# Encoder block: the last tile's convolution ahead of the last low halves, its turn between two projection pieces

### What does this kernel compute?

```python
h = rmsnorm(x, pre_mix_norm[i])
proj = h @ w_in[i]
z, xBC, dtf_raw, dtb_raw, q, k, v, gate_a, gate_b = _split_cols(proj, IN_SIZES)
xBC = jax.nn.silu(depthwise_conv(xBC, conv_w[i], conv_b[i]))      # 5 taps over tokens
xs, Bm, Cm = _split_cols(xBC, (SSD_D_INNER, SSD_GN, SSD_GN))
...
y = bidirectional_ssd(xs, dt_f, dt_b, A_f, A_b, Bm, Cm) + D_skip[i][:, None] * xs
y = rmsnorm(y * jax.nn.silu(z), ssd_norm[i])
y_ssd = y @ w_ssd_proj[i]
y_attn = windowed_gqa(q, k, v, attn_sink[i]) @ w_attn_proj[i]
mix = (jax.nn.sigmoid(gate_a) * y_ssd + jax.nn.sigmoid(gate_b) * y_attn) @ w_out[i]
x = x + rmsnorm(mix, post_mix_norm[i])
h2 = rmsnorm(x, pre_ffn_norm[i])
g, u = _split_cols(h2 @ w_ffn_in[i], (D_FF, D_FF))
f = (jax.nn.silu(g) * u) @ w_ffn_out[i]
x = x + rmsnorm(f, post_ffn_norm[i])
```

### What was edited?

VectorE: of the four low halves that stood ahead of the last tile's convolution, only that of attention piece 4 stays there. Those of pieces 5 and 6 come right behind the convolution, then the decay minimum and the last tile's weighting, then the low half of piece 7, and only then the first four `y_low`. TensorE: the first two turns of `y` stand behind piece 4 where they stood behind piece 3, and the last tile is turned right behind them, ahead of pieces 5 to 7. ScalarE's, GpSimd's and the DMA queues' programs are unchanged.

```diff
                 if i > 1:
-                    for n in soon(i):
+                    for n in soon(i)[:1 if i == STEPS - 1 else None]:
                         lo(n)
                 conv(i)
...
+            lo(PIECE["attn", 5])
+            lo(PIECE["attn", 6])
+            decay_min(PAIRS - 1)
+            turned_out(STEPS - 1)
+            lo(PIECE["attn", 7])
             for t in range(4):
                 y_low(t)
-            decay_min(PAIRS - 1)
             dve.wait_ge(S("piece_done"), NP1)
             dve.wait_ge(S("zg_done"), 4)
             ve.tensor_tensor(halves(y_attn[:]), ps[:, 6:8, :], halves(gate[:, 1, :]), ALU.mult).then_inc(S("y_attn_done"), 1)
-            turned_out(STEPS - 1)
             late_lo(0)
...
-            own_rows(POST[STEPS - 1][:4])
+            own_rows(POST[STEPS - 1][:5])
             turn_y(0)
             turn_y(1)
-            own_rows(POST[STEPS - 1][4:])
             turn(STEPS - 1)
+            own_rows(POST[STEPS - 1][5:])
             state(PAIRS - 1)
```

### Where does the old version spend its time?

The page is one execution under the profiler, slowest core; times in us unless marked ns, Lnnn a source line. Parts: engine busy times, 40 slices in busy tenths (PEclk is TensorE's granted clock), DMA queues, the critical chain, the costliest instruction groups (busy, mean ns, idle before and its releaser), DMA issues.

```text
span 607.4 us, 8523 instructions; the slowest of 8 cores (599.2 to 607.4 us)
## 1 busy us (share of the span) xinstructions
PE 574.6 (95%) x2744; PEld 467.1 (77%) x2744; DVE 473.4 (78%) x597; ACT 341.4 (56%) x401; POOL 101.7 (17%) x89
## 2 busy tenths in 40 slices
PE   5989999999899999999999999999959899999995
PEld 2688887877687788788888788888838666888884
DVE  3988999689868766657697786778697997899883
ACT  3655264653725454453545653676468747787771
POOL 2000001762511041401311501050132000000000
PEclk9889999999999999999999999999979999999998
DMA  8953014735114111131147548446599998999970
GB/s 231 312 180 105 2 69 141 122 122 57 48 16 55 36 37 69 36 36 69 41 140 202 153 159 204 135 152 205 164 312 340 346 262 301 316 337 351 343 252 35
DMA packets 22157, 98.56 MB, mean 162 GB/s; under 512 B 2466, under 2 KB 2786, under 8 KB 16354
## 3 DMA queue, kind: packets, MB, share of 16 engines
q1 hardware_dynamic: 19730, 93.79, 47.5%
q10 hardware_dynamic: 2384, 4.23, 6.5%
HBM read 97.45 MB, written 0.56 MB: 161 GB/s over the span
## 4 chain that ended last, share of the span: by engine, by line
PE 78%; DVE 9%; DMA 5%; issue 4%; ACT 3%; DVEq 0%; SPq 0%; ACTq 0%
PE ps L1296 12%; PE ps L1298 12%; PE ps L1297 12%; PE ps L1304 9%; PE ps L1305 8%; PE ps L1307 8%; DMA lraw<-wp 3%; PE ps L1406 3%; PE ps L1420 2%; PE ps L1526 2%; PE ps L1546 2%; PE ps L1422 1%; DVE xr L895 1%; DVE llo L1171 1%; DVE h_all L903 1%
## 5 line engine op out<-in xcount | busy, mean ns | idle before, releaser
L1296 PE MATMUL ps<-h_all,whi 128*128 128x512 f32 (+1 forms) x336 | 134.0, 399 | 1.4 <-DVE craw L946 1.1
L1298 PE MATMUL ps<-h_all,wlo 128*128 128x512 f32 (+1 forms) x336 | 131.0, 390 | 0.0
L1297 PE MATMUL ps<-h_all,whi 128*128 128x512 f32 (+1 forms) x336 | 130.8, 389 | 0.0
L936 DVE SCALAR_TENSOR_TENSOR cacc<-praw,cols_sb,cacc 128x1024 f32<-128x1024 f32 x80 | 110.5, 1381 | 9.8 <-ACT cacc L571 1.5
L1171 DVE TENSOR_TENSOR llo<-lraw,lhi 128x2048 fp32r<-128x2048 f32 x45 | 101.7, 2303 | 11.6 <-ACT lhi L766 11.3
L917 DVE TENSOR_TENSOR wlo<-wraw,whi 128x1024 fp32r<-128x1024 f32 x76 | 98.0, 1330 | 14.7 <-ACT whi L529 14.5
L529 ACT CAST whi<-wraw 128x1024 fp32r<-128x1024 f32 x76 | 77.8, 1047 | 26.8 <-DMA wraw<-wp 23.2
L766 ACT CAST lhi<-lraw 128x2048 fp32r<-128x2048 f32 x45 | 84.0, 1910 | 6.1 <-DMA lraw<-wp 4.4
L1296 PEld LDWEIGHTS ps<-h_all,whi 128*128 128x128 f32 x336 | 63.6, 189 | 17.7 <-issue 5.9
L1298 PEld LDWEIGHTS ps<-h_all,wlo 128*128 128x128 f32 x336 | 63.6, 189 | 12.8
L1297 PEld LDWEIGHTS ps<-h_all,whi 128*128 128x128 f32 x336 | 63.6, 189 | 11.9
(11 more groups left out here) (234 smaller groups left out, 987.9 us busy)
## 6 DMA issues: line engine op xcount, KB each, us to landing
lraw<-wp SPq DMA_DIRECT2D x45, 1024.0 KB, 11.8
wraw<-wp SPq DMA_DIRECT2D x76, 512.0 KB, 6.1
seg<-cum_d ACTq DMA_DIRECT2D x16, 256.0 KB, 7.6
xr<-xt SPq DMA_DIRECT2D x4, 640.0 KB, 12.8
xr<-xt SPq DMA_DIRECT2D x4, 384.0 KB, 6.4
post<-post SPq DMA_DIRECT2D x2, 512.0 KB, 8.2
x_res<-x_own SPq DMA_DIRECT2D x1, 512.0 KB, 9.0
out<-result SPq DMA_DIRECT2D x2, 256.0 KB, 2.2
```

The source lines that it names most:

```text
L936: ins = ve.scalar_tensor_tensor(dst[:], src[:, :, j:j + CHUNK], w(j), dst[:], ALU.mult, ALU.add)
L1296: te.matmul(dst, wh[:, w], cols_(h_hi, k), start=k == 0, stop=False, skip_group_check=True)
L1297: te.matmul(dst, wh[:, w], cols_(h_lo, k), start=False, stop=False, skip_group_check=True)
L1298: ins = te.matmul(dst, wl[:, w], cols_(h_hi, k), start=False, stop=k == KT - 1, skip_group_check=True)
```

### What were the times without the change?

| | us |
|---|---|
| median of 3 runs | 608.2 (607.28 to 608.38) |
| the profiled execution | 608.97; its slowest core spans 607.4, the eight cores 599.2 to 607.4 |
| TensorE busy | 574.6 (95%) |
| VectorE busy | 473.4 (78%) |
| ScalarE busy | 341.4 (56%) |
| one late piece: low half on VectorE (L1171) | 2.303, x45 |
| one late piece: high half on ScalarE (L766) | 1.910, x45 |
| a late piece, from DMA issue to landing (median) | 11.8 |

### Faster or slower?

Change in run time: -0.48%.

The changed kernel takes 606.16 us (median of 15 runs) beside 608.33 us for the kernel before. The ratio is 0.9952, with a 95% interval of 0.9936 to 0.9968, so the change saves 2.9 us (2.0 to 3.9). Executions in which the cores of one die ran at a lower clock are left out of all ratios but not out of the medians: without its two such runs the changed kernel's median is 605.45 us, and a later repeat of it has one run of eight outside that state and so gives no ratio.

What follows compares the result with a forecast made beforehand. The prediction took a chain through the last tile (convolution, silu, turn, weighting) as the bound: 3.1 us less TensorE idle time, partly given back, leaves 2.3 us, so 608.2 - 2.3 = 605.9 us, range 604.0 to 608.0.

Steps and rivals of the forecast that it cites:

- TensorE would wait 4.2 us for the silu, in place of 5.49 and 1.85 us of waiting: Ahead of the last tile's turn: the convolution's silu ends near 443.6, so TensorE's idle time falls from 7.3 to 4.2 us.
- Pieces 5 to 7 would cover the weighting's wait: Between the last tile's turn and the state: three attention pieces fill TensorE's 1.85 us of waiting for the weighting.
- 4.2 us of idleness would still make the clock fall, and the slow stretch would give some of the gain back: Behind TensorE's idle time: turn, three pieces and state take 8.5 us at full speed, with 4 to 8 us at 1.2 GHz.
- The first late piece would start near 455.5, 2.3 us earlier, and most of it would reach the end: From TensorE's first late piece to the end: start 455.5 instead of 457.89, most of the 2.3 us kept, giving 605.9 us.
- DMA, with four pieces issued later, would keep up: DMA queues: pieces 5 to 8 of the second phase issue some 8 us later; five already queued keep DMA busy.
- 3.1 us of idle time: TensorE before the state: idle time falls from 7.3 to 4.2 us, 3.1 us less.
- 0.8 would be given back: Between the state and the first late piece: of 3.1 us saved, some returns through the slow clock, leaving 2.3 us.

### Why was the prediction right?

The time was forecast as 605.9 us, within 604.0 to 608.0, and faster; it is 606.16 us, and the ratio 0.9952 (0.9936 to 0.9968) of 608.33 us is a gain of 2.9 us where 2.3 were forecast.

**The main cause** is the earlier start of the last tile's convolution. The kernel before cut four low halves ahead of it and started its taps at 442.23 us; the changed one cuts one and starts them at 437.07. With this part alone, the turn left in its old place, the kernel ran at 0.9959 (0.9946 to 0.9972) and, again, at 0.9964 (0.9943 to 0.9985) of the time before, beside 0.9952 for the whole change. With the turn moved alone it ran at 1.0099, 614.03 us: TensorE then idled 9.25 us ahead of the turn. The earlier start works in two ways that these runs don't part fully: TensorE waits less ahead of the last pair's state product, and it spends less time at 1.2 GHz behind its waits.

Step by step. Means are over the eight cores of one profile. "The stage" runs on each core from the turn of the last tile but one to the turn of x1 (the sum behind the first residual), and took 73.92 us before and 70.67 after. It is good to about 1 us only: the kernel with the earlier convolution alone gave 72.35 and 71.09 us in two profiles.

- *TensorE would wait 4.2 us for the silu, in place of 5.49 and 1.85 us of waiting.* It waited 4.62 us on the slowest core; over eight cores, idle time ahead of the state fell from 6.50 to 4.03 us, 2.5 us less where 3.1 were forecast. The turn was to start at 443.6 and started at 443.93. On that core the taps ran later than forecast, 437.07 to 442.52 us where 435.8 to 441.3 was forecast, because the one low half ahead of them took 2.94 us and not 1.3: GpSimd ran beside it. On the three cores where it did not, TensorE waited 3.05 to 3.74 us for the silu.
- *Pieces 5 to 7 would cover the weighting's wait.* They do: no idle time is left before the state's first matmul. But this is worth little. The kernel with the earlier convolution alone keeps a wait of 2.17 us there and is slower than the whole change by too little to be told apart in the times; in the profiles its stage took 71.09 and 72.35 us, the whole change's 70.67 and, on six cores of a second profile, 70.06. Part of what the covered wait gives is taken by a new one: behind the last piece come `y_attn` and the first late low half, 1.23 and 2.28 us on VectorE, and TensorE waits 0.60 us for them, 1.48 on a core with a fast clock.
- *4.2 us of idleness would still make the clock fall, and the slow stretch would give some of the gain back.* This step failed for the kernel as a whole. It holds on the slowest core of the profile, which ran at 0.51 of full speed from 443.93 to 449.85 and had 6.8 us of slow clock, where 4 to 8 were forecast. But on two of the eight cores the clock did not fall at all, and on four it was low for a third as long (a mean of 0.95 where most cores had 0.85 before): over 34 us of this stage the mean granted clock rose from 0.86 to 0.95. At 1.2 GHz as the lower of two levels, 0.86 is 9.8 us of slow clock and 0.95 is 3.4. So the clock added to the gain.

  How much it added is an estimate. With the earlier convolution alone TensorE's idle time hardly fell (6.50 to 6.16 us), and still the slow clock went from 9.8 to 4.7 us and the stage came down 1.6 us. Filler matmuls (whose result nobody reads) in TensorE's wait, three of them in the changed kernel, kept its clock at 1.00 on all cores, and its stage took 69.68 us. For the kernel before at full clock there are two workings. Ten fillers kept its clock up but delayed the turn; with that delay taken off, its stage comes to 70.80 us. With four fillers two cores kept full speed, and by their rows it comes to 71.4. A third count takes the waits as they are: 2.5 us less ahead of the state, 0.7 us more ahead of the first late piece (0.71 on the mean core, none before), which leaves 1.5 us for matmuls that ran faster. So of the 3.25 us that the stage gained, 1.1 to 1.8 are order alone and 1.5 to 2.1 come from the clock. This split is an estimate from one profile of each kernel, and the times don't confirm it: four fillers took 2.0 us off the stage of the kernel before, and 1.0 us (0 to 1.9) off its time. What the times make likely is that the clock isn't the whole cause: with fillers in both kernels the changed one stays ahead, 603.53 to 607.45 us, more than the 0.04 of granted clock between the two profiles leaves room for (2.6 us of slow stretch, which costs at most 1.3).
- *The first late piece would start near 455.5, 2.3 us earlier, and most of it would reach the end.* It started at 455.61, 2.28 us earlier, on the slowest core, and 3.2 us earlier on the mean of the eight. The same 3.2 us were there at the turn of x1 (70.67 against 73.92 us), and both kernels took 102.2 us from there on.
- *DMA, with four pieces issued later, would keep up.* It did: from 443 to 520 us ScalarE, which casts each piece first, waited for no DMA on any core, and cast the fifth to eighth late pieces in one go (7.30 us).

So the sum was near by luck, since its terms were not: forecast were 3.1 us of idle time, of which 0.8 would be given back, most of all to the slow clock; by the third count 2.5 us of idle time went, 0.7 came back as a new wait, and the clock gave 1.5 us where it was to take. What stays open is how the time divides between order and clock, and whether the place of the turn is worth anything above the noise.

### What carries over to other kernels?

Where a long chain (convolution, silu, turn, weighting) waits behind short preparations for work that isn't urgent, count which of them the next stage needs last; here moving three low halves behind the chain's head was worth 0.4%. When work is to cover a wait, see what stands behind that work: here `y_attn` and the first late low half had to follow it, and became the new wait. An idle time of TensorE that is cut from 6.5 to 4.0 us can give more than the difference, as the slow-clock stretch can shrink with it (9.8 to 3.4 us here); read that from all cores, because the slowest one of a single profile may be the exception. And when work is taken away ahead of a chain, look at what other engines do at that moment: here one low half was left, and GpSimd's subtraction could hold it up by 1.7 us with nothing behind it to hide that.

### What did the runs show of the hardware?

**GpSimd and VectorE got in each other's way just at the one low half that was left ahead of the convolution.** The two lines of the changed kernel on core 0, GpSimd's timeline and VectorE's:

```profile
433.68 1.90 POOL L432 TENSOR_TENSOR seg<-seg,acum_own 128x1024 f32<-128x1024 f32 x1 [24.60 <-DMA seg<-cum_d]
433.72 2.94 DVE L917 TENSOR_TENSOR wlo<-wraw,whi 128x1024 fp32r<-128x1024 f32 x1 [0.58 <-ACT whi L529]
```

The low half (L917) started 0.04 us after GpSimd's subtraction, at 433.72, and took 2.94 us; on cores 3, 6 and 7, where GpSimd's subtraction had ended before, it took 1.22 to 1.23 us. On core 5 it was 2.84 us, again with both starting together. On cores 1, 2 and 4 they overlapped in part, and it took 1.55 to 1.92 us. On all five it ended 1.07 to 1.09 us after GpSimd's operation did. Cores 0 and 5 had the latest last turns of the eight, 13.49 and 13.39 us into the stage, and core 0 was the slowest of the execution. The Trainium skill, "SBUF — State Buffer", section "SBUF: two separate sides", calls the port pair that VectorE shares with GpSimd an "exclusive lock", "not a bandwidth split", and says that a VectorE operation with two SBUF inputs takes it too when the GpSimd operation reads SBUF. Both are so here, and the trace agrees: 1.23 and 1.90 us make 3.13 if one waits for the other, and 2.94 was measured.

With the convolution moved alone, the low half came first on four cores. There GpSimd's subtraction took 2.27 to 2.68 us, and a small operation of VectorE behind the low half (L931, the taps' edges) waited in its turn (GpSimd's and VectorE's timelines, core 0):

```profile
433.31 2.68 POOL L432 TENSOR_TENSOR seg<-seg,acum_own 128x1024 f32<-128x1024 f32 x1 [24.64 <-DMA seg<-cum_d]
434.14 2.10 DVE L931 TENSOR_TENSOR praw<-praw,rows_sb 128x14 f32<-128x14 f32 x4
```

It took 2.10 us instead of 0.39. TensorE's wait for the next low half was 4.61 or 4.62 us on these four cores, 3.79 and 3.84 on the two where GpSimd came first, and 2.91 and 2.92 on the two without an overlap. In a second profile of the same kernel no core had an overlap, and all eight waited 2.91 or 2.92 us; the stage took 71.09 us there and 72.35 in the first. The kernel before had such overlaps too, on core 4 three low halves took 4.91 us instead of 3.50, but VectorE then waited 0.97 us for ScalarE all the same, so part of it was hidden.

**The clock could fall in the idle time, or only after it.** In the kernel before, core 2 was granted 0.80 over the 5.40 us from 443.60 to 449.00, in which TensorE ran no matmul. But with the convolution moved alone, core 1 was granted 1.00 through its 3.84 us of idleness and 0.71 in the 5.80 us of work behind it:

```profile
438.46:442.30 3.84, 0.01 (x1) 0.03 (x1) 3.73 (x4) 2.76 (x9) 0.00 (x0) 1.00 1.01 326
442.30:448.10 5.80, 5.80 (x19) 4.54 (x20) 3.76 (x7) 3.60 (x4) 1.75 (x2) 0.71 1.03 335
```

And idle times of one length differed: after 3.05 us the changed kernel's core 3 ran on at full speed, while after 2.91 us core 4 of the repeated run with the convolution alone had 0.74 in the 5.55 us that followed. In that run all eight cores had the same two waits, 2.91 or 2.92 and then 2.17 us, and the granted clock over 34 us was 0.90 on three of them, 0.95 on three and 1.00 on two.
